# Five output tiles of a convolution layer as float32r halves, with two norm factors in PSUM and a mean moved behind the taps

**Profile.** The page is one execution under the profiler, slowest core; times in us unless marked ns, Lnnn a source line. Parts: engine busy times, 40 slices in busy tenths (PEclk is TensorE's granted clock), DMA queues, the critical chain, the costliest instruction groups (busy, mean ns, idle before and its releaser), DMA issues.

```text
span 353.8 us, 6015 instructions; the slowest of 8 cores (350.0 to 353.8 us)
## 1 busy us (share of the span) xinstructions
PE 336.9 (95%) x2444; PEld 275.1 (78%) x2444; DVE 187.3 (53%) x298; ACT 149.8 (42%) x254; POOL 82.4 (23%) x92
## 2 busy tenths in 40 slices
PE   1999998898999999999999999999999999999995
PEld 1998887676999999999999999999949733333331
DVE  1574788233566899889887757566147500101000
ACT  2642433143645666666765363635046712211000
POOL 0143235634100586433446000101020000000000
PEclk9999999899999999999999999999999999999999
DMA  7969966756999999975996748384999999999992
GB/s 153 344 178 199 257 206 187 190 152 184 299 344 344 345 342 342 381 245 183 252 360 232 257 157 308 133 333 133 307 330 341 339 349 349 337 351 350 340 346 80
DMA packets 20091, 96.06 MB, mean 271 GB/s; under 512 B 2352, under 2 KB 8416, under 8 KB 9312
## 3 DMA queue, kind: packets, MB, share of 16 engines
q1 hardware_dynamic: 18256, 94.23, 80.6%
q10 hardware_dynamic: 1776, 1.42, 1.9%
q0 software_dynamic: 32, 0.02, 0.0%
HBM read 91.78 MB, written 0.29 MB: 260 GB/s over the span
## 4 chain that ended last, share of the span: by engine, by line
PE 73%; DMA 13%; DVE 5%; issue 3%; ACT 3%; SPq 1%; POOL 0%; ACTq 0%; DVEq 0%; POOLq 0%
PE bank L451 30%; PE bank L453 13%; DMA w_raw<-in_w_all 11%; PE bank L467 11%; PE bank L428 10%; PE bank L479 3%; DMA w_raw_in_hi<-in_w_all 2%; ACT w_hi L736 2%; DVE gate_scaled L993 1%; DVE w_lo L952 1%; PE bank L674 1%; SPq L363 1%; PE bank L651 1%; PE bank L680 1%; DVE rstd L983 0%
## 5 line engine op out<-in xcount | busy, mean ns | idle before, releaser
L952 DVE TENSOR_TENSOR w_lo<-w_raw,w_hi 128x1024 fp32r<-128x1024 f32 x74 | 92.2, 1274 | 29.6 <-ACT w_hi L736 29.5
L736 ACT ACTIVATE w_hi<-w_raw 128x2048 fp32r<-128x2048 f32 x37 | 70.7, 1910 | 21.0 <-PE bank L453 17.3
L451 PE MATMUL bank<-operand,w_hi 128*128 128x384 f32 x256 | 73.8, 362 | 0.0
L451 PE MATMUL bank<-hidden,w_hi 128*128 128x384 f32 x256 | 73.5, 360 | 0.0
L453 PE MATMUL bank<-hidden,w_lo 128*128 128x192 f32 x256 | 64.3, 251 | 0.0
L453 PE MATMUL bank<-operand,w_lo 128*128 128x192 f32 x256 | 63.9, 250 | 0.0
L453 PEld LDWEIGHTS bank<-hidden,w_lo 128*128 128x128 f32 x256 | 49.0, 191 | 0.0
L453 PEld LDWEIGHTS bank<-operand,w_lo 128*128 128x128 f32 x256 | 48.8, 191 | 0.0
L451 PEld LDWEIGHTS bank<-hidden,w_hi 128*128 128x128 f32 x256 | 48.1, 188 | 0.0
L451 PEld LDWEIGHTS bank<-operand,w_hi 128*128 128x128 f32 x256 | 48.0, 187 | 0.0
L1246 POOL TENSOR_TENSOR hidden<-relu_squared,hidden 128x192 fp32r<-128x192 f32 x32 | 32.7, 1032 | 59.4 <-ACT hidden L809 59.4
(11 more groups left out here) (197 smaller groups left out, 413.2 us busy)
## 6 DMA issues: line engine op xcount, KB each, us to landing
w_raw<-in_w_all SPq DMA_DIRECT2D x68, 1024.0 KB, 11.8
w_raw_in_lo<-in_w_all SPq DMA_DIRECT2D x7, 1024.0 KB, 17.7
w_raw_in_hi<-in_w_all SPq DMA_DIRECT2D x7, 1024.0 KB, 15.2
stack<-glu SPq DMA_DIRECT2D x30, 110.0 KB, 3.6
w_raw_in_residual<-in_w_all SPq DMA_DIRECT2D x2, 1024.0 KB, 22.9
w_raw_in_hi<-in_w_all SPq DMA_DIRECT2D x4, 256.0 KB, 7.1
residual<-in_x_t SPq DMA_DIRECT2D x4, 222.0 KB, 7.0
squares<-bias_scratch ACTq DMA_DIRECT2D x2, 384.0 KB, 8.5
```

Of the source, the lines that this page charges most:

```text
L451: pe.matmul(bank[:, 0:2 * width], wh[:, kk, js], operand.rearrange("p h t -> p (h t)"), start=start, stop=False)
L736: act.activation(hi_of(c)[:], raw(c)[:], ACT.Copy).then_inc(w_hi_done, 1)
L952: ins = dve.tensor_tensor(out=lo_of(c)[:, cols], in0=raw(c)[:, cols], in1=hi_of(c)[:, cols].bitcast(F32), op=ALU.subtract)
```

**Timings so far.**

| what | before |
|---|---|
| median of 3 runs | 355.66 us |
| profiled execution, its own time | 355.63 us |
| span of its slowest core (core 1); all cores | 353.8 us; 350.0 to 353.8 |
| PE, DVE, ACT, POOL busy | 95%, 53%, 42%, 23% of the span |
| chain that ended last | PE 73%, DMA 13%, DVE 5%, issue 3%, ACT 3% |
| granted TensorE clock, 53 to 69 us; from 69 us to 152 us | 0.89; 1.00 |
| w_raw chunk issued behind tile 4's stack | 60.34 us |
| multiply by rstd (L993) of tile 6's gate; of tile 6's value | 1.63 us; 0.39 us |
| start of the last tile's taps (L479) | 80.50 us |
| DMA busy share in 80 to 88, 88 to 110, 110 to 152 us | 0.63, 1.01, 0.99 |

**Computes.**

```python
def conformer_conv(x, norm_g, w_in, b_in, dw, dw_b, ln_g, ln_b, w_out, b_out):
    h = rms_norm(x, norm_g)
    u = h @ w_in + b_in                       # 1024 -> 2048
    a, gate = jnp.split(u, 2, axis=-1)
    u = a * jax.nn.sigmoid(gate)
    u = lax.conv_general_dilated(...) + dw_b  # 31 causal taps, one filter per channel
    u = jax.nn.silu(layer_norm(u, ln_g, ln_b))
    return u @ w_out + b_out                  # 1024 -> 1024

def reference(x, ...):
    for i in range(DEPTH):                    # DEPTH = 2
        x = x + (conformer_conv(...) if i % 2 == 0 else swa_sink_attention(...))
        x = x + sq_relu_mlp(x, mlp_norm_g[i], w_up[i], w_down[i])
    return x
```

**Modification.** Three of the eight w_out tiles stay plain (PLAIN_OUT = 3), and five run as float32r halves. Chunk 9 is plain in its first tile and split in its second (C_HALF), 10 and 11 are wholly split. The operand's halves (YS) are made after the silus, six low halves on VectorE and two on GpSimd, and lie where the diagonals were. Chunks 8 and 9 are issued behind tile 3's stack, 10 and 11 behind tile 4's, none behind 5 and 6. ScalarE splits chunks 9 and 10 before it copies the first mean, and chunk 11 after tile 7. The first mean's matmul stands behind tile 4's taps, and tile 4's conv result is read out inside tile 7's gating. rstd is copied to PSUM and multiplied from there in split tiles; the reciprocal of the layer norm is written to PSUM.

```diff
-SPLIT = list(range(PLAIN_IN, C_OUT)) + list(range(C_UP0, C_Q))
+PLAIN_OUT = 3
+C_HALF = C_OUT + PLAIN_OUT // 2
+SPLIT = list(range(PLAIN_IN, C_OUT)) + list(range(C_HALF, C_Q))
...
-BEHIND_STACK = (1, 1, 1, 1, 1, 1, 0, 1)
+BEHIND_STACK = (1, 1, 1, 2, 2, 0, 0, 1)
+YS_DVE = 6
...
+                if m >= LAG:
+                    conv_taps(m - LAG)
                 if m == LN_FIRST + LAG:
                     pe.wait_ge(first_sum, LN_FIRST - 1)
                     pe.wait_ge(rows_done, 1)
                     pe.matmul(PS[6][:, 0:W], ONES, YA[:], start=True, stop=True).then_inc(mean_mm, 1)
-                if m >= LAG:
-                    conv_taps(m - LAG)
...
-                landed(pe, c)
                 for j in range(2):
                     if i >= 2:
                         pe.wait_ge(x_done, 2 * (i - 2) + j + 1)
-                    plain_tile(c, j, banks[j], Y, W)
+                    if 2 * i + j < PLAIN_OUT:
+                        landed(pe, c)
+                        plain_tile(c, j, banks[j], Y, W)
+                        continue
+                    pe.wait_ge(*split_of(c))
+                    for k in range(KT):
+                        if 2 * i + j == PLAIN_OUT:
+                            ...
+                        mm = split_product(banks[j], c, j, k, YS[:, k], k == 0, k == KT - 1)
+                    mm.then_inc(tile_mm, 1)
...
                 if m == LN_FIRST + LAG:
+                    hi_of_chunk(C_HALF)
+                    hi_of_chunk(C_OUT + 2)
                     act.wait_ge(mean_mm, 1)
                     act.activation(MU[:], PS[6][:, 0:W], ACT.Copy, scale=1.0 / (LN_FIRST * P)).then_inc(mean_done, 1)
...
+            hi_of_chunk(C_OUT + 3)
+            for e in range(LN_FIRST, KT - 1):
+                deviation_square(e)
             act.preload_act_table(ACT.Sqrt)
-            for e in range(LN_FIRST, KT):
-                deviation_square(e)
+            deviation_square(KT - 1)
...
+            for k in range(KT):
+                act.wait_ge(silu_done, k + 1)
+                act.activation(YS[:, k, 0, :], Y[:, k, :], ACT.Copy).then_inc(ys_hi, 1)
...
+            dve.tensor_copy(PS[7][:, 0:WU], R[:]).then_inc(r_in_bank, 1)
...
-                dve.tensor_tensor(out=dst[:], in0=dst[:], in1=R[:], op=ALU.mult).then_inc(done, 1)
+                dve.tensor_tensor(out=dst[:], in0=PS[7][:, 0:WU], in1=dst[:], op=ALU.mult).then_inc(done, 1)
...
                 scaled(m, 0, TG, CG, gate_right, gate_scaled)
+                if m == LN_FIRST + LAG + 1:
+                    conv_tile(LN_FIRST)
...
-                if m >= LAG:
+                if m == KT - 2:
+                    lo_of_chunk(C_HALF)
+                if m >= LAG and m - LAG != LN_FIRST:
                     conv_tile(m - LAG)
+            lo_of_chunk(C_OUT + 2)
             conv_tile(KT - 2)
+            lo_of_chunk(C_OUT + 3)
             conv_tile(KT - 1)
...
-            step(dve, dve.reciprocal(RL[:], RL[:]))
+            step(dve, dve.reciprocal(PS[5][:, 0:W], RL[:]))
             for m in range(KT):
                 dve.wait_ge(yd_done, m + 1)
-                dve.tensor_tensor(out=Y[:, m, :], in0=Y[:, m, :], in1=RL[:], op=ALU.mult).then_inc(yn_done, 1)
+                dve.tensor_tensor(out=Y[:, m, :], in0=PS[5][:, 0:W], in1=Y[:, m, :], op=ALU.mult).then_inc(yn_done, 1)
```

More of the change, by code:

```diff
@@ L99, in places @@
     n_first = len(first)
-    released = list(range(PLAIN_IN, C_OUT + 2)) + [C_UP0, C_OUT + 2, C_UP0 + 1, C_OUT + 3] + list(range(C_UP0 + 2, C_Q))
+    released = list(range(PLAIN_IN, C_OUT)) + [C_OUT + 2, C_OUT + 3, C_OUT, C_HALF] + list(range(C_UP0, C_Q))
     place, before = [], []
@@ L213, in build @@
         STACK = [sb(f"stack{s}", [P, SHIFTS, STK]) for s in range(STACK_RING)]
+        diagonals_at = base[0]
         DG = [sb(f"diag{s}", [P, GROUPS, SHIFTS, QUARTER]) for s in range(STACK_RING)]
+        after_diagonals = base[0]
+        base[0] = diagonals_at
+        YS = sb("conv_split", [P, KT, 2, W], F32R)
+        assert base[0] <= after_diagonals
+        base[0] = after_diagonals
         TG = sb("gate_scaled", [P, WU])
@@ L288, in build @@
         ac_done, a_hi, a_lo, sq_done = sem("ac_done"), sem("a_hi"), sem("a_lo"), sem("sq_done")
-        stat_mm, root_done, r_done, r_inv = sem("stat_mm"), sem("root_done"), sem("r_done"), sem("r_inv")
+        stat_mm, root_done, r_done, r_in_bank = sem("stat_mm"), sem("root_done"), sem("r_done"), sem("r_in_bank")
         dve_step, pool_step = sem("dve_step"), sem("pool_step")
@@ L304, in build @@
         yn_done, silu_done = sem("yn_done"), sem("silu_done")
+        ys_hi, ys_lo, ys_lo_last = sem("ys_hi"), sem("ys_lo"), sem("ys_lo_last")
         x_done = sem("x_done")
@@ L349, in lo_of, with split_part @@
             return WL[NTH_SPLIT[c] % SPLIT_RING]
+        def split_part(c, tile):
+            return tile[:].rearrange("p (k n) -> p k n", k=KT)[:, :, P:2 * P] if c == C_HALF else tile[:]
         def split_of(c):
@@ L391, in chunk @@
                 elif before in NTH_SPLIT and PLACE[c] < RAW_RING:
+                    if before == C_HALF:
+                        sp.wait_ge(tile_mm, used(before) - 1)
                     sp.wait_ge(*split_of(before))
@@ L558, in _ @@
                         pe.wait_ge(x_done, 2 * (i - 2) + j + 1)
-                    plain_tile(c, j, banks[j], Y, W)
+                    if 2 * i + j < PLAIN_OUT:
[5 more added lines that the diff above has]
+                        if 2 * i + j == PLAIN_OUT:
+                            if k < YS_DVE:
+                                pe.wait_ge(ys_lo, k + 1)
+                            else:
+                                pe.wait_ge(ys_lo_last, k + 1 - YS_DVE)
+                        mm = split_product(banks[j], c, j, k, YS[:, k], k == 0, k == KT - 1)
+                    mm.then_inc(tile_mm, 1)
             for i in range(HT // 2):
@@ L735, in hi_of_chunk @@
                     act.wait_ge(tile_mm, used(SPLIT[n - SPLIT_RING]))
-                act.activation(hi_of(c)[:], raw(c)[:], ACT.Copy).then_inc(w_hi_done, 1)
+                act.activation(split_part(c, hi_of(c)), split_part(c, raw(c)), ACT.Copy).then_inc(w_hi_done, 1)
             for k in range(KT):
@@ L798, in _ @@
             for k in range(KT):
-                if k in (2, 4):
-                    hi_of_chunk(C_UP0 + k // 2 - 1)
+                if k in (4, 5):
+                    hi_of_chunk(C_UP0 + k - 4)
                 act.wait_ge(x_done, k + 1)
@@ L949, in lo_part @@
                     return
+                if c == C_HALF:
+                    if part == 0:
+                        dve.wait_ge(w_hi_done, NTH_SPLIT[c] + 1)
+                        dve.tensor_tensor(out=split_part(c, lo_of(c)), in0=split_part(c, raw(c)),
+                                          in1=split_part(c, hi_of(c)).bitcast(F32),
+                                          op=ALU.subtract).then_inc(split_of(c)[0], 1)
+                    return
                 cols = slice(part * CHUNK // parts, (part + 1) * CHUNK // parts)
@@ L990, in scaled @@
                     return
+                dve.wait_ge(r_in_bank, 1)
                 dve.wait_ge(right_done, m - PLAIN_IN + 1)
                 step(dve, dve.tensor_tensor(out=dst[:], in0=bank[:, 0:WU], in1=right[:], op=ALU.add))
-                dve.tensor_tensor(out=dst[:], in0=dst[:], in1=R[:], op=ALU.mult).then_inc(done, 1)
+                dve.tensor_tensor(out=dst[:], in0=PS[7][:, 0:WU], in1=dst[:], op=ALU.mult).then_inc(done, 1)
             def gated(m):
@@ L1044, in _, with residual, up_operand_low @@
             dve.wait_ge(rl_root, 2)
-            step(dve, dve.reciprocal(RL[:], RL[:]))
+            step(dve, dve.reciprocal(PS[5][:, 0:W], RL[:]))
             for m in range(KT):
                 dve.wait_ge(yd_done, m + 1)
-                dve.tensor_tensor(out=Y[:, m, :], in0=Y[:, m, :], in1=RL[:], op=ALU.mult).then_inc(yn_done, 1)
-            for k in range(KT):
+                dve.tensor_tensor(out=Y[:, m, :], in0=PS[5][:, 0:W], in1=Y[:, m, :], op=ALU.mult).then_inc(yn_done, 1)
+            def residual(k):
                 bank = PS[k % 4]
-                if k in (3, 5):
-                    lo_of_chunk(C_UP0 + (k - 3) // 2)
                 dve.wait_ge(tile_mm, 2 * C_OUT + k + 1)
-                dve.scalar_tensor_tensor(out=x_tile(k), in0=bank[:, 0:W], scalar=par("b_out", k), in1=x_tile(k),
-                                         op0=ALU.add, op1=ALU.add).then_inc(x_done, 1)
+                first = dve.scalar_tensor_tensor(out=x_tile(k), in0=bank[:, 0:W], scalar=par("b_out", k),
+                                                 in1=x_tile(k), op0=ALU.add, op1=ALU.add)
+                if k < PLAIN_OUT:
+                    first.then_inc(x_done, 1)
+                    return
+                step(dve, first)
+                dve.tensor_tensor(out=x_tile(k), in0=bank[:, W:2 * W], in1=x_tile(k), op=ALU.add).then_inc(x_done, 1)
+            def up_operand_low(k):
```

(24 more changed lines are left out.)

**Estimate beforehand.** TensorE was taken to bound the kernel where the change acts, with gaps where it waits for other engines. The terms -1.9 (halves), -0.8 (up product), -0.9 (reciprocal) and +0.5 (late taps) gave about -3.1 us: 352.6 us, range 348.6 to 355.8.

**Outcome.** The edit hardly moved the run time (+0.41%).

The changed kernel took 357.81 us (median of 20 runs), the kernel before 356.53 us (20 runs). The ratio is 1.0041, 95% interval 1.0027 to 1.0056: slower by about 1.5 us. That is small, but clear of the noise, and on the other side of the prediction.

A forecast was written before the change was run, and what follows sets the result against it.

The forecast's parts named there:

- The mean comes late, near 69 to 70 us.: Convolution layer: with ScalarE splitting chunk 10 first, the first mean comes near 69 to 70 us instead of 64.4.
- The last taps start near 81 us, against 80.50: a loss of 0.5 us.: End of the convolution layer: the late mean puts the last tile's taps near 81 us, costing about 0.5 us.
- Five tiles in halves save 1.9 us.: w_out: five tiles as float32r halves take 2.25 us each instead of 2.63, saving 1.9 us.
- The up product follows at once, 0.8 us more.: Between w_out and up product: VectorE's new order removes a 0.83 us pause, for up to 0.8 us more.
- The 2.25 us of an up tile: Up product: time of one tile in halves, (150.58 - 110.16) / 18, used as the cost of a split w_out tile.
- The reciprocal falls to 0.4 us.: Layer norm: the 1.36 us reciprocal, running against GpSimd's subtractions, takes some 0.4 us into PSUM, 0.9 us less.
- TensorE's wait for the first sum goes.: Ahead of tile 4's taps: moving the mean removes TensorE's wait of 2.42 us, with little of it expected at the end.
- the slower rival: Chunk 10 lands 5 us later still, last taps near 86 us: 357.6 us; chance 0.10 for slower by over 0.5%.
- the main case: Chunk 10, issued at about 60.3 us, lands after 6.5 us or more; last taps near 81 us, kernel 352.6 us.
- What is won or lost in the convolution layer reaches the end.: Convolution layer to kernel end: chunks are refilled at TensorE's pace, so what is won there should reach the end.

**Why the prediction was wrong.**

The kernel was forecast at 352.6 us, 3 us faster, and came out about 1.5 us slower, above the range's 355.8.

**The main cause of the measured loss** is where ScalarE splits chunk 10 of the weights: ahead of the copy of the first mean, the one over conv tiles 0 to 3. On the eight cores it waited there 3.17 us on average for the chunk's DMA, and worked 1.9 us on it. The mean was copied at 69.40 us instead of 63.09. GpSimd's subtractions, the last diagonals and the last gate's mask stand in a row behind it, so the last tile's taps started 1.93 us later on average. TensorE was idle ahead of them, ran at a lower clock on six of the eight cores, and needed 4.05 us instead of 2.86 for them on average. This 3.1 us outweighs the 1.42 us that the float32r halves save. With the split moved behind tile 7's stack copies and nothing else, the last glu came 3.1 us earlier than after the change. The ratio to before was 0.9998 (0.9962 to 1.0035) instead of 1.0041 (1.0027 to 1.0056), and as these intervals overlap it is the trace that shows it. With the chunk issued one tile earlier and nothing else, the ratio was 0.9989 (0.9972 to 1.0006), clear of the changed kernel's.

Point by point:

- *The mean comes late, near 69 to 70 us.* Right: its copy began at 66.9 to 71.6 us over the cores, and took 0.31 us. But two sizes in it were off and nearly cancelled, which is luck. The chunk was issued at 58.5 us on average and not at 60.3, and ScalarE began to split it 9.1 us later, where the forecast had 6.5 or more. The 6.5 us was the median of three chunks in the kernel before; the last of them, issued at 60.34 us, took 9.2.
- *The last taps start near 81 us, against 80.50: a loss of 0.5 us.* This is the step that failed most. The 81 us was good (80.34 on average, 80.50 on the profiled core). The 80.50 us of before was not: it came from the one profiled core, the slowest, whose taps of tile 4 had taken 3.96 us where every other core needed 2.81. Over all cores the last taps had started at 78.41 us (76.70 to 80.50). The loss was 1.93 us and not 0.5.
- *Nothing was set down for the clock.* The second miss of the same step. In 80.5 to 85 us of the changed kernel the granted clock on the profiled core is 0.62, a mixture of the levels of 1.2 and 2.4 GHz, behind idle time; before the change it was 1.00 on that core over the last taps. With useless matmuls put into the idle time, the taps took 2.81 us on every core. The kernel before had a sign of it: on core 1 the granted clock was 0.83 from 60 to 70 us, and the 3.96 us of tile 4's taps came behind 2.42 us of idle time. By these runs a late operand can be paid for twice. The Trainium skill, in "TensorE: Matmul & The Clock Gate", part 1, on what is actually happening, has it that an idle array is throttled to half rate and activity lifts the throttle. The trace agrees, with the 0.62 and the 4.49 us of the profiled core.
- *Five tiles in halves save 1.9 us.* Right in kind, too large in size: w_out took 19.32 us instead of 20.74 on average, 1.42 us less. Taking the three plain tiles at 20.74 / 8 = 2.59 us, a split tile cost (19.32 - 7.78) / 5 = 2.31 us, where the forecast had 2.25. It had 2.63 us for a plain one, from a sum that counts the last matmul's end.
- *The up product follows at once, 0.8 us more.* Wrong reading. The row at 110.16 us in the chain of waits is not the first up matmul. That one is at 109.03 us, 20.74 us after w_out began, and there never was a gap to win:

```profile
109.03 0.48 PE L451 MATMUL bank<-operand,w_hi 128*128 128x384 f32 x1
```

- The 2.25 us of an up tile came from the same row. From 109.03 us it is (150.58 - 109.03) / 18 = 2.31 us, just what a split tile of w_out then took.
- *The reciprocal falls to 0.4 us.* Wrong: 1.35 us before, and 1.36 us into PSUM on all eight cores. It was not waiting for GpSimd: the kernel before has the same operation on the same shape at 265.37 and 269.84 us of core 1, with GpSimd at rest, and it needs 1.35 us there too. The time into PSUM is 1.36 us / 192 = 7.1 ns for each of a partition's elements, 1.36 us in all, where the multiplication of the same shape with one operand in PSUM takes 0.36 us in all. The Trainium skill, "VectorE: DVE Perf Modes", on the fixed hardware budget, has the reciprocal as an iterative division with a repeat count of 8, which fits an operation that is slow by itself.
- *TensorE's wait for the first sum goes.* Right: no gap in 60 to 70 us, and in the kernel before this move alone made the up product start 1.05 us earlier, in one execution.
- *The outcome named as the slower rival* had chunk 10 landing 5 us late and the last taps at 86 us. The mechanism is the one that acted, but at the landing time of the main case.
- *What is won or lost in the convolution layer reaches the end.* Right: 1.72 us at the start of the up product, 1.46 us at the end. In the profiled executions of the variants the mean span moved with the start of the up product to within 0.3 us, but for the one with the split moved late, where the up product started 0.3 us earlier than before the change and the mean span was 0.4 us longer.

With the measured sizes the sum would have been +1.93 + 1.19 - 1.42, or +1.7 us, where the forecast had -3.1. Of the 4.8 us between them 1.4 are the start of the last taps, 1.2 the clock, 0.8 the gap that was none, 0.9 the reciprocal and 0.5 the halves. The start read from the wrong core does not turn the sum by itself: with 81 us against 78.41 the forecast would have been -1.0 us.

**What to carry to other kernels.**

An engine that works in program order must not wait for a bulk transfer ahead of a short instruction that a chain hangs on: check, for every piece of work that is moved forward, whether its data is there at that time, and what stands behind it on the same engine. A stage's start should be taken from all cores before it is compared with an estimate, as the slowest core's profile can hold a delay of its own. An idle TensorE costs its idle time and can then cost its clock, so a delay of 2 us ahead of a short burst of matmuls can cost 3. A chain of waits leaves out work that overlaps, so the first row of a line in it need not be that line's first instruction: the timeline has it.

**What the runs showed of the hardware.**

- The same 64 tap matmuls took 2.81 us or up to 4.49 us. In the changed kernel the slow ones came behind idle time, but not all that came behind idle time were slow: TensorE was busy for 4.25 of the 8 us ahead of the last taps both on core 4 and on core 7, and they took 2.81 us on the one and 4.49 us on the other. On core 3 it was the taps of tile 6 that took 4.49 us, and the last ones 2.81. What decides it is not settled by these runs.
- The multiply of tile 6's gate by rstd took 1.40 to 1.64 us with both inputs in SBUF, and 0.39 us on all eight cores with rstd in PSUM. On core 1 before, it ran from 60.90 to 62.53 us, while GpSimd wrote the diagonals from 60.37 to 62.28 us. On all eight cores it ended 0.23 to 0.25 us after GpSimd's instruction did, however late it had begun. The same multiply of tile 6's value, with GpSimd at rest, took 0.39 us from SBUF too. The Trainium skill, "GPSIMD Engine Reference", section 1, Specifications, states that GpSimd shares its SBUF interfaces with VectorE and contends with instructions that have two SBUF inputs; the trace agrees.
- The eight silus behind the norm took 3.61 us on the profiled core in place of 4.52, once VectorE's multiplications ahead of them read one operand from PSUM. It gained nothing, as the first two w_out tiles, which take the silus' results one by one, need 20.74 / 4 = 5.19 us, more than either.
